# Causal mask of a fused decoder trunk: from a matmul on the scores to a GpSimd select on the probabilities

## What was changed

The mask leaves the scores: the mask matmuls are gone, and so are the identity and the mask matrix among the constants. After the exponential, an `affine_select` on GpSimd writes 0 over those of the first 128 columns of a diagonal block whose key lies behind the query. The last two key blocks of a pass (256 and 128 columns) put their scores side by side in one bank, and one exponential of 384 columns takes both into one `pt` buffer, which is given back after the second of its two products. The scheduler's clock model takes 0.4 us for a select.

```diff
-            return 0.1
+            return 0.4 if meth == "affine_select" else 0.1
...
-                        for i in range(4 * j + 4):
+                        for i in range(4 * j + 3):
                             yield U("pe", ..., take=[(banks, 1), (ptp, 1)])
...
-                            r = i - 4 * j
-                            c0 = 128 * max(r, 0)
-                            n = 512 - c0
                             sbk, pt = banks.get(), ptp.get()
-                            ii = (i % 4) * 128
-                            mm(sbk, sbk.ap[:, 0:n], k_.ap[:, ii:ii + 128], q_.ap[:, c0:512], True, r < 0, [k_, q_], n=n)
-                            if r >= 0:
-                                mm(sbk, sbk.ap[:, 0:128], IDENT, MASKB, False, True, [r_const], n=128)
-                            A("act", "activation", [sbk], [pt], n=n, out=pt.ap[:, 0:n], in_=sbk.ap[:, 0:n], func=AF.Exp)
+                            cols = []
+                            for i2 in ((i, i + 1) if i == 4 * j + 2 else (i,)):
+                                c0 = 128 * max(i2 - 4 * j, 0)
+                                at = cols[-1][2] + cols[-1][3] if cols else 0
+                                cols.append((i2, c0, at, 512 - c0))
+                            for i2, c0, at, n in cols:
+                                ii = (i2 % 4) * 128
+                                mm(sbk, sbk.ap[:, at:at + n], k_.ap[0:128, ii:ii + 128], q_.ap[0:128, c0:512], True, True, [k_, q_], n=n)
+                            w = cols[-1][2] + cols[-1][3]
+                            A("act", "activation", [sbk], [pt], n=w, out=pt.ap[:, 0:w], in_=sbk.ap[:, 0:w], func=AF.Exp)
+                            for i2, c0, at, n in cols:
+                                if i2 >= 4 * j:
+                                    A("pool", "affine_select", [pt], [pt], n=128, out=pt.ap[:, at:at + 128], in_=pt.ap[:, at:at + 128], pattern=[[1, 128]],
+                                      compare_op=ALU.is_ge, fill=0.0, base=0, channel_multiplier=-1)
                             banks.put(sbk)
-                            queue.append((pr, j, hh, i, c0, n, pt))
+                            for i2, c0, at, n in cols:
+                                queue.append((pr, j, hh, i2, c0, n, pt, at, i2 == cols[-1][0]))
...
-                            mm(ob, ob.ap[:, c0:512], va, pt.ap[:, 0:n], i == 0, i == last, [pt, v], n=n)
-                            ptp.put(pt)
+                            mm(ob, ob.ap[:, c0:512], va, pt.ap[:, at:at + n], i == 0, i == last, [pt, v], n=n)
+                            if done:
+                                ptp.put(pt)
```

More of the change, by code:

```diff
@@ L20 @@
 EPS = 1e-6
-NEG = -30000.0
 ENGS = ("pe", "act", "dve", "pool", "sp")
@@ L226, in _host_consts @@
 def _host_consts():
[L227 to L236, removed]
+    cb = np.zeros((128, 12 * 128), np.float32)
+    cb[:64, 0:64] = 1.0 / 64
+    cb[64:, 64:128] = 1.0 / 64
+    cb[:, 128:256] = 1.0 / 128
+    cb[:, 256:384] = 1.0 / 1024
+    cb[:, 384:512] = 1.0
     for h in range(8):
         base = 64 if h % 2 == 0 else 0
-        q0 = 768 + (h // 2) * 128 + base
-        k0 = 768 + (4 + h // 2) * 128 + base
+        q0 = 512 + (h // 2) * 128 + base
+        k0 = 512 + (4 + h // 2) * 128 + base
         for j, r in enumerate((h, 32 + h, 64 + h)):
@@ L354, in build @@
     mem_d = nc.dram_tensor("mem", [128, 4, 512], F32, kind="ExternalInput").ap()
-    cbf_d = nc.dram_tensor("cbf", [128, 14 * 128], BF16, kind="ExternalInput").ap()
+    cbf_d = nc.dram_tensor("cbf", [128, 12 * 128], BF16, kind="ExternalInput").ap()
     pv_d = nc.dram_tensor("pvec", [128, PV_N], F32, kind="ExternalInput").ap()
@@ L370, in build @@
         RB = sb("RB", [128, RB_BYTES // 2], BF16)
-        cbf = sb("cbf_s", [128, 14 * 128], BF16)
+        cbf = sb("cbf_s", [128, 12 * 128], BF16)
         pv = sb("pv_s", [128, PV_N], F32)
@@ L398, in build @@
         r_kvd = [[Res() for _ in range(2)] for _ in range(4)]
[L400 to L405, removed]
+        BD64 = cbf[:, 0:128]
+        ONES128 = cbf[:, 128:256]
+        ONESD = cbf[:, 256:384]
+        ONE1 = cbf[:, 384:512]
         EPSC = pv2[:, 12:13]
@@ L790, in qkv @@
             yield U("pe", ev=[("ct", l, tb)], rd=[ct[tb % 2]], take=[(banks, 1)])
-            aug(768, qt[key, pr, tb])
+            aug(512, qt[key, pr, tb])
             yield U("pe", rd=[ct[tb % 2]], take=[(banks, 1)])
-            aug(1280, kt[key, pr, tb])
+            aug(1024, kt[key, pr, tb])
             fire("qkv", key, pr, tb)
@@ L833, in att_s @@
                             banks.put(sbk)
-                            queue.append((pr, j, hh, i, c0, n, pt))
-                            fire("s", key, pr, j, hh, i)
+                            for i2, c0, at, n in cols:
+                                queue.append((pr, j, hh, i2, c0, n, pt, at, i2 == cols[-1][0]))
+                                fire("s", key, pr, j, hh, i2)
                         drop(qt[key, pr, j][hh])
@@ L851, in att_pv @@
                             yield U("pe", ev=ev, rd=lambda: [queue[0][6]], take=[(banks, 1)] if ob is None else [])
-                            _, _, _, _, c0, n, pt = queue.pop(0)
+                            _, _, _, _, c0, n, pt, at, done = queue.pop(0)
                             if ob is None:
```

## The computation

```python
def forgetting_attention(q, k, v, log_f):
    c = jnp.cumsum(log_f, axis=1).transpose(0, 2, 1)  # (B,H,T)
    scale = hd ** -0.5
    for i in range(t // Q_BLOCK):
        qs, ke = i * Q_BLOCK, (i + 1) * Q_BLOCK
        s = jnp.einsum('bhqd,bhkd->bhqk', q[:, :, qs:ke], k[:, :, :ke]) * scale
        s = s + (c[:, :, qs:ke, None] - c[:, :, None, :ke])
        mask = (qs + jnp.arange(Q_BLOCK))[:, None] >= jnp.arange(ke)[None, :]
        p = jax.nn.softmax(jnp.where(mask, s, -jnp.inf), axis=-1).astype(v.dtype)
        outs.append(jnp.einsum('bhqk,bhkd->bhqd', p, v[:, :, :ke]))

def reference(x, mem, ...):
    h = x
    for l in range(DEPTH):
        h = h + hybrid_mixer(rmsnorm(h, norm_mix[l]), ...)   # attention, short convolution, gates
        h = h + memory_attention(rmsnorm(h, norm_mem_q[l]), rmsnorm(mem, norm_mem_kv[l]), ...)
        h = h + swiglu(rmsnorm(h, norm_ffn[l]), ...)
    return h
```

## Where the time went without the edit

| what | value |
|---|---|
| median of the runs | 4662.4 us |
| the profiled execution's own time | 4666.29 us |
| its span, slowest core | 4664.7 us (cores 4648.6 to 4664.7) |
| TensorE matmuls (PE) | 4474.5 us busy, 96%, 22872 instructions |
| TensorE weight loads (PEld) | 2106.6 us, 45%, overlap PE |
| ScalarE (ACT) | 2731.8 us, 59%, 4859 instructions |
| VectorE (DVE) | 2328.8 us, 50% |
| GpSimd (POOL) | 596.9 us, 13%, 1160 instructions |
| chain of waits, by engine | PE 89%, ACT 5%, issue 2%, DMA 2%, DVE 1% |

### Its profile

How to read it: one execution, slowest core, us unless ns; L and a number is a source line. 1 busy time by engine, 2 the same in 40 slices (tenths; PEclk the granted TensorE clock), 3 DMA queues, 4 the chain that set the end, 5 groups by cost and what they waited for, 6 DMA issues and landing times.

```text
span 4664.7 us, 71642 instructions; the slowest of 8 cores (4648.6 to 4664.7 us)
## 1 busy us (share of the span) xinstructions
PE 4474.5 (96%) x22872; PEld 2106.6 (45%) x22872; DVE 2328.8 (50%) x3629; ACT 2731.8 (59%) x4859; POOL 596.9 (13%) x1160
## 2 busy tenths in 40 slices
PE   5988899998999999999899999999999999999999
PEld 2443444444444444444444444444444444444444
DVE  4636434466534644446543563444654365444544
ACT  5646674467455685556744577555655367754643
POOL 0110001110111101111011110111111110011111
PEclk9999999999999999999999999999999999999999
DMA  6452225443555323444345432344335543244455
GB/s 149 75 90 42 50 45 78 80 63 63 86 89 89 57 47 54 75 78 64 72 75 97 78 53 53 56 81 68 67 75 79 95 76 50 47 70 76 79 85 106
DMA packets 176182, 339.46 MB, mean 73 GB/s; under 512 B 19536, under 2 KB 36560, under 8 KB 175440
## 3 DMA queue, kind: packets, MB, share of 16 engines
q0 software_dynamic: 157248, 281.87, 39.1%
q1 hardware_dynamic: 18288, 52.44, 3.4%
q10 hardware_dynamic: 288, 0.56, 0.0%
HBM read 592.48 MB, written 24.12 MB: 132 GB/s over the span
## 4 chain that ended last, share of the span: by engine, by line
PE 89%; ACT 5%; issue 2%; DMA 2%; DVE 1%; POOL 0%; ACTq 0%; DVEq 0%; POOLq 0%
PE ps L148 89%; ACT f L148 3%; ACT pt L148 2%; DMA wfr<-wf 1%; DMA RB<-wp 1%; DVE RB L148 1%; DVE uT L148 0%; ACT sq L148 0%; DVE f L148 0%; POOL RB L148 0%; ACTq L147 0%; DVE hT L148 0%; DVEq L147 0%; DVE small L148 0%; POOLq L147 0%
## 5 line engine op out<-in xcount | busy, mean ns | idle before, releaser
L148 PE MATMUL ps<-uT,RB 128*128 128x512 bf16 x10752 | 2463.3, 380 | 43.4 <-ACT pt L148 17.2
L148 PE MATMUL ps<-RB 128*128 128x512 bf16 (+3 forms) x7168 | 1656.2, 366 | 37.5 <-ACT pt L148 14.4
L148 PEld LDWEIGHTS ps<-uT,RB 128*128 128x128 bf16 x10752 | 1046.6, 98 | 1300.8 <-issue 76.4
L148 ACT ACTIVATE f<-ps 128x512 f32<-128x512 f32 (+1 forms) x864 | 514.3, 595 | 1238.0 <-PE ps L148 1230.8
L148 POOL DMA_DIRECT2D RB<-wp x1088 | 575.6, 532 | 4035.4 <-PE ps L148 4010.5
L148 PEld LDWEIGHTS ps<-RB 128*128 128x128 bf16 x7168 | 686.0, 98 | 823.3 <-issue 97.8
L148 DVE TENSOR_TENSOR f<-ps,f 128x512 f32<-128x512 f32 x672 | 460.4, 690 | 1186.1 <-ACT f L148 942.8
L148 ACT ACTIVATE pt<-ps 128x512 bf16<-128x512 f32 (+3 forms) x1408 | 652.2, 540 | 158.7 <-PE ps L148 156.2
L148 ACT ACTIVATE f<-f 128x512 f32<-128x512 f32 (+2 forms) x1057 | 663.7, 628 | 99.0 <-ACT f L148 2.6
L148 DVE TENSOR_TENSOR hT<-ps,hT 128x512 f32<-128x512 f32 x640 | 436.5, 689 | 374.8 <-PE ps L148 372.7
L148 DVE TENSOR_TENSOR RB<-ps,f 128x512 bf16<-128x512 f32 (+1 forms) x608 | 418.2, 690 | 303.4 <-ACT f L148 160.1
(11 more groups left out here) (35 smaller groups left out, 839.9 us busy)
## 6 DMA issues: line engine op xcount, KB each, us to landing
RB<-wp POOLq DMA_DIRECT2D x960, 256.0 KB, 4.3
RB<-wp POOLq DMA_DIRECT2D x128, 224.0 KB, 3.5
kvs<-RB SPq DMA_DIRECT2D x32, 448.0 KB, 3.4
RB<-kvs SPq DMA_DIRECT2D x32, 448.0 KB, 4.8
out<-hT SPq DMA_DIRECT2D x32, 256.0 KB, 3.4
hT<-x SPq DMA_DIRECT2D x3, 2048.0 KB, 29.0
f<-memn SPq DMA_DIRECT2D x16, 256.0 KB, 4.5
hT<-x SPq DMA_DIRECT2D x4, 512.0 KB, 11.0
```

The costliest lines, as they stand in the source:

```text
L148: ins = getattr(eng, o.fn[0])(**o.fn[1])
```

## On the chip

Run time went down by 0.89%.

The changed kernel takes 4623.2 us (median) against 4662.8 us: ratio 0.9911, 95% interval 0.9888 to 0.9935, about 41 us or 0.9% faster. The profiled execution spans 4615.9 us on its slowest core, 48.8 us less than before.

The account below looks back on a forecast made before the run. TensorE, busy 96% of the span, was taken to bound the kernel: 4662.4 - 28 (mask matmuls) - 5 (exponentials) + 10 (exposed selects) = 4639 us, 8 times in 10 between 4612 and 4672.

Parts of the forecast that it names:

- 5 us less for the exponentials that ScalarE no longer runs: ScalarE is busy 59% and TensorE waits for probabilities only 67 us in all, so 5 us of saved time is counted.
- 10 us given back by selects that TensorE waits for: GpSimd selects between exponential and product with values: 25 of 512 expose 0.4 us of latency, 10 us; other matmuls fill most.
- these two terms of the sum: TensorE's saving of 28 us for the mask matmuls' columns, and 10 us added by exposed GpSimd selects.
- The saving is 512 x 0.054 = 28 us: TensorE: each of 512 removed mask matmuls saves its 128 columns, 0.054 us at about 0.42 ns a column.
- ScalarE's 23 us: ScalarE: one 384-column exponential (0.47 us) replaces two (0.39 and 0.26 us), some 0.18 us less 128 times.
- The selects: cost right, hiding right: GpSimd: a select takes 0.3 us, 0.4 with its semaphore; other matmuls fill most of this latency.
- the rival of the prediction: GpSimd: selects queue behind weight loads or run long; about 170 hold TensorE 0.6 us, 102 us, giving 4736 us; no separate chance.
- Order was allowed 10 us either way: Whole kernel: the order of all the work also shifts, by perhaps 10 us either way; nothing added to the sum.

## Review

### Why the prediction was right in its number and wrong in its reasons

The forecast was 4639 us: 28 us less for the columns of the mask matmuls, 5 us less for the exponentials that ScalarE no longer runs, and 10 us given back by selects that TensorE waits for. The time, 4623 us, lies in its range of 4612 to 4672. The gain came from elsewhere, so that the number came out is in good part luck: with the order held, the mask matmuls left out and the selects sent in their place, the kernel got 15 us slower (1.0033), where these two terms of the sum make it 18 us faster.

**Main cause: a better instruction order, which the scheduler made when the last two key blocks of a pass shared one score bank and one probability buffer in place of two each.** With the mask matmuls still there, no selects, and the two exponentials still separate, so with the work of the kernel before, instruction for instruction, the shared bank and buffer in the order of the changed kernel gave 0.9920 of the time of before (0.9890 to 0.9950), 37 of the 41 us. That is shown. That the sharing is what makes the order better is argued, from pairs that differ in the sharing and in the order that it leads to:

| mask and scheduler's model | own bank and buffer | shared | sharing is worth |
|---|---|---|---|
| matmuls, as before | 1 | 0.9959 | 19 us |
| matmuls, model of the change (0.4 us for a select that isn't sent, matmuls not counted) | 1.0001 | 0.9922 | 37 us |
| selects, model of the change | about 0.996 | 0.9911 | about 24 us |

The whole right column also has the merged exponential; with the exponential split again the middle row reads 0.9920, so that is no part of it. The last two rows are one pair of orders: in the traces both kernels of a column run the same order, masks and selects apart. The model of the change without the sharing gave 1.0001: it helps only together with the sharing.

Where it shows: with the work of before in the new order, TensorE's idle time fell from 190.2 to 168.4 us, and its busy time, on the same matmuls, from 4474.5 to 4455.4 us. Its wait on the exponentials fell from 66.7 us to 30.0 us (31.5 us in the changed kernel), while its wait on VectorE's `RB` rose from 18.7 us to 39.8 us:

```profile
PE ps L148 <- DVE RB L148: 39.8, 57, 2.7
```

Part of the fall in busy time can be TensorE's clock. Its mean granted value (1 is 2.4 GHz; stretches at 1.2 GHz lower it, most of them in the first 600 us) in the kernel before and in the one that has its work in the new order:

```profile
die 0 (median of its cores): 4656.3 us, clock 0.994
die 1 (median of its cores): 4654.7 us, clock 0.994
```
```profile
die 0 (median of its cores): 4618.4 us, clock 0.996
die 1 (median of its cores): 4619.3 us, clock 0.996
```

An estimate from these: 0.002 of some 4640 us, at most 9 of the 37 us. In the middle row of the table the clock is 0.992 without the sharing and 0.995 to 0.996 with it, which by the same estimate is up to some 16 us of that difference. Whether the order brings the clock with it, no run tests.

Much of the wait on the exponentials is not for probabilities. In the view of the tile `uT` (projections, which read nothing that an exponential writes), of the kernel before, of the one that has its work in the new order, and of the changed one (releaser: us, times):

```profile
  ACT pt L148: 27.6, 35
```
```profile
  ACT pt L148: 5.4, 9
```
```profile
  ACT pt L147: 5.7, 9
```

What a projection can wait for there is its own output: a PSUM bank that an exponential of the attention still reads. Such stops fall from 35 to 9 in the new order. But the gain does not follow them. The same line with the sharing in the order that the scheduler picks without the model of the change (19 us gained), and with that model without the sharing (nothing gained):

```profile
  ACT pt L148: 23.5, 26
```
```profile
  ACT pt L148: 14.3, 19
```

So it is not shown that a free bank is how the sharing helps, and no run took bank and buffer apart or gave the kernel before one more of either.

**The failed step: "The saving is 512 x 0.054 = 28 us".** The prediction took every column that TensorE, the busiest engine, no longer runs as time saved. The price of a mask matmul was read nearly rightly (3.62 us for 16 x 512 columns is 0.44 ns a column as it stands, not 0.42, which would make it 29 us), but not all of it lies on the path. With the matmuls simply left out and the order held, the kernel gained 14 us (0.9970): busy fell by 24.8 us and 10.2 us of it came back as waiting. In the new order, putting them back and taking the selects out moved the ratio only from 0.9911 to 0.9922, some 5 us, within the intervals of the two. The whole change of mask, matmul to select, is thus worth about 5 us with the sharing, and about 18 without it (1.0001 to 0.996), each in one and the same order, and it costs 15 us in the order of before.

**ScalarE's 23 us were mis-sized, and its 5 us did not show.** The listed durations of an exponential (0.39 and 0.26 us) overlap with the next one. In the kernel that sends the merged exponential as two, two of 512 columns take 1.09 us together, not twice 0.60. From the pages, ScalarE's busy time is 2713.1 us merged and 2720.7 us split: 7.6 us for 128 exponentials, 0.06 us each, not 0.18. In time it gave nothing (0.9922 and 0.9920).

**The selects: cost right, hiding right only by the schedule.** A select took 0.293 us where 0.3 was estimated, and TensorE waited for one four times, 1.8 us. Whatever held a select up in GpSimd's queue cost TensorE no more than that. But where the scheduler did not know of them, the same selects cost 29 us against no mask at all, with 20.3 us of TensorE waiting for GpSimd in 50 places. So the rival of the prediction, some 170 selects that hold TensorE for 102 us, was real, if smaller; with the selects' 0.4 us in the clock model that wait was 0.9 us without the sharing and 1.8 us with it. VectorE's products of two operands in SBUF (`uT<-hT,pv_s,f`) took 747 ns on average before and 744 after, but none of them ran at the same time as a select. The Trainium skill ("SBUF — State Buffer", section "SBUF: two separate sides") lets such an operation and one of GpSimd exclude each other on a shared port. The longest select of the changed kernel fits that: it began during another such product and ended 0.15 us after it (start us, us).

```profile
174.01 0.75 DVE L147 SCALAR_TENSOR_TENSOR f<-f,pv_s,f 128x512 f32<-128x512 f32 x1
174.18 0.73 POOL L147 TENSOR_SCALAR_AFFINE_SELECT pt<-pt 128x128 bf16<-128x128 bf16 x1
```

The Trainium skill ("PSUM — Partial Sum Buffer", section "The four PSUM rules") says that GpSimd cannot reach PSUM, which would rule out a select on the scores; no run here tried it.

**Order was allowed 10 us either way, and had no term of its own.** The kernel before, untouched but for 0.1 us more latency in the clock model behind ScalarE, took 31 us more (1.0067); 0.05 us more behind TensorE changed nothing (0.9996). One pair of orders that differ by 19 us would thus prove little. For the sharing speak two pairs of orders in one direction: with every mask matmul in place, the four orders without it took 0.9996 to 1.0067 of the time of before, the two with it 0.9959 and 0.9922. What stays open is whether the bank or the buffer counts, and how much of the 37 us is this one order being a good one: only 19 us came in the other order with the sharing.

### What to carry to other kernels

Where a list scheduler builds the instruction order, hold that order to price a change (count without sending, send without counting) before crediting the instructions that it removed: here identical work differed by 37 us. Count buffers and PSUM banks per unit of work as a possible cost of their own: here the orders made with one bank and one buffer fewer gained 19 and 37 us, the removed matmuls by themselves 14. An operation added off the critical path has to be known to the scheduler, or the bottleneck engine waits for it, 20.3 us here.

### What the runs showed of the hardware

Exponentials that follow each other without a pause overlap. In the kernel that sends the merged exponential as two (timeline: start, us; then the page's groups with busy us, mean ns):

```profile
80.88 1.09 ACT L148 ACTIVATE pt<-ps 128x512 bf16<-128x512 f32 x2
```
```profile
L148 ACT ACTIVATE pt<-ps 128x512 bf16<-128x512 f32 x1024 | 540.8, 597 | 70.5 <-PE ps L148 68.2
L148 ACT ACTIVATE pt<-ps 128x256 bf16<-128x256 f32 x128 | 49.3, 385 | 20.5 <-PE ps L148 20.0
L148 ACT ACTIVATE pt<-ps 128x128 bf16<-128x128 f32 x128 | 36.5, 285 | 0.0
```

1024 of 512 columns are busy 540.8 us, 528 ns each, where one lists 597 ns; splitting 384 columns into 256 and 128 adds 0.06 us of busy time. On GpSimd, a select over 128 x 128 bf16 took 293 to 295 ns on average, in the three kernels that had it.
